# The gate and up products of four gated stages in Strassen's form, and dots that read their tokens from PSUM

### Which function is being tuned?

```python
D_MODEL, SEQ, D_FF = 1024, 256, 2816

def swiglu(h, w_gate, w_up, w_down):          # h: 256 x 1024
    return (jax.nn.silu(h @ w_gate) * (h @ w_up)) @ w_down

def second_block(x, ...):
    for i in range(DEPTH):                    # DEPTH = 2
        h = swiglu(rms_norm(x, g[0]), ffn_w_gate[i, 0], ffn_w_up[i, 0], ffn_w_down[i, 0])
        x = x + 0.5 * rms_norm(h, g[1])
        ...                                   # dilated attention (i = 0) or retention (i = 1)
        h = swiglu(rms_norm(x, g[4]), ffn_w_gate[i, 1], ffn_w_up[i, 1], ffn_w_down[i, 1])
        x = x + 0.5 * rms_norm(h, g[5])

def peer_block(xb, eb, gb):                   # 128 tokens, 128 picks each
    ub = jnp.take(u, eb, axis=0)
    hb = jax.nn.gelu(jnp.einsum('tkd,td->tk', ub, xb), approximate=False)
    vb = jnp.take(v, eb, axis=0)
    return jnp.einsum('tk,tkd->td', gb * hb, vb)
```

### What was edited?

A piece's product is taken as a 2 x 2 block product: tokens in two tiles of 128, the 1024 inner columns in two halves, the piece's columns in two halves of 128 each of gate and of up. Seven block products replace the eight (Strassen's scheme in Winograd's form), each of four f32 matmuls with 128 tokens stationary and 256 weight columns moving. VectorE makes four combinations of the token tiles once a stage (`row_sums`), and for each piece four of the weight quarters (`near_differences`, `far_difference`) and the sums of the products (`add_pairs`, `add_shared`, `add_mixed`). Hidden values come out with tokens on the partitions, so TensorE turns each piece by four transposes (`turn`), and ScalarE copies more. Down weights get a third slot, and the loop over pieces is written out. Pieces 0 to 3 of the first gated stage keep their form. Apart from that, the last 102 of the 512 dots read the tokens from two PSUM banks, into which ScalarE copies them.

```diff
         ffh = part(2, 2, SEQ)
-        ffs = part(2, 2, SEQ)
+        products = part(4, KD // 2, 2, P)
+        rowsums = part(4, KD // 2, P)
+        tokens = part(2, 2 * NT, 2 * P)
+        copies = part(2, 2, 2, 2 * P)
+        shared = part(2 * P)
+        wd3 = part(2, D)
...
+        def near(j):
+            return pb[:, 7 - 2 * (j % 2), :]
+
+        def far(j):
+            return pb[:, 6 - 2 * (j % 2), :]
+
+        def quarter(wk, kh, nh):
+
+            return wk[:, :, kh * (KD // 2):(kh + 1) * (KD // 2), nh * P:(nh + 1) * P]
+
+        def slot_view(s):
+            return w[:, s, :].rearrange("p (a k n) -> p a k n", a=2, k=KD)
+
+        def downs_of(j):
+            return wd[:, j % 3] if j % 3 < 2 else wd3
...
+                def tokens_of(t, kh):
+                    return lambda k: hT[:, kh * (KD // 2) + k, t * P:(t + 1) * P]
+
+                def combined(i):
+                    return lambda k: rowsums[:, i, k, :]
+
+                def product(o, half, rows, cols, first=False):
+
+                    for k in range(KD // 2):
+                        ins = nc.tensor.matmul(o[:, half * 2 * P:(half + 1) * 2 * P], rows(k), cols[:, :, k, :],
+                                               start=first and k == 0, stop=k == KD // 2 - 1, skip_group_check=True)
+                    return ins
+
+                def columns(i):
+                    return products[:, i].rearrange("p k a n -> p a k n")
+
+                def opening(j, between=None):
+
+                    s = used[j] = next_slot()
+                    n = filledw[s].add(32)
+                    mark.setdefault("pieces", []).append((s, n))
+                    pe.wait_ge(w_ready[s], n)
+                    product(near(j), 0, tokens_of(0, 0), quarter(slot_view(s), 0, 0), first=True)
+                    if between is not None:
+                        between()
+                    product(near(j), 1, tokens_of(0, 1), quarter(slot_view(s), 1, 0)).then_inc(first_summed, 1)
+
+                def mixing(j):
+
+                    z = z0 + j
+                    if j >= begin + 2:
+                        pe.wait_ge(hidden_ready, z - 1)
+                    pe.wait_ge(rows_combined, y + 2)
+                    pe.wait_ge(near_ready, 2 * z + 2)
+                    product(far(j), 0, combined(0), columns(0), first=True)
+                    product(far(j), 1, combined(1), columns(1)).then_inc(pair_summed, 1)
+
+                def closing(j):
+
+                    z = z0 + j
+                    pe.wait_ge(rows_combined, y + 4)
+                    pe.wait_ge(far_ready, 2 * z + 2)
+                    pe.wait_ge(first_copied, z + 1)
+                    product(near(j), 0, combined(2), columns(2)).then_inc(shared_summed, 1)
+                    pe.wait_ge(pair_copied, z + 1)
+                    product(far(j), 0, combined(3), quarter(slot_view(used[j]), 1, 1)).then_inc(w_free[used[j]], 1)
+                    product(far(j), 1, tokens_of(1, 1), columns(3)).then_inc(piece_summed, 1)
+
+                def turn(j):
+
+                    pe.wait_ge(hidden_tokens, z0 + j + 1)
+                    for h in range(2):
+                        for t in range(NT):
+                            c = (h * NT + t) * P
+                            ins = nc.tensor.transpose(far(j)[:, c:c + P], tokens[:, (z0 + j) % 2, NT * t + h, 0:P], ident)
+                    ins.then_inc(turned_back, 1)
+
...
+                def down(j):
+                    s = j % 3
+                    pe.wait_ge(wd_ready[s], filledwd[s].add(16))
+                    pe.wait_ge(hidden_ready, z0 + j + 1)
+                    down_of(j, range(NT), ffh[:, j % 2]).then_inc(wd_free[s], 1)
...
+                    opening(EARLY)
                     pe.wait_ge(act_pe, from_act.n + EARLY + 3)
-                    gate_up(EARLY, between=lambda: piece_turn(3, EARLY + 3))
-                    pe.wait_ge(act_pe, from_act.add(2 * EARLY))
+                    mixing(EARLY)
+                    piece_turn(3, EARLY + 3)
                     for j in range(2, EARLY):
-                        pe.wait_ge(wd_ready[j % 2], filledwd[j % 2].add(16))
-                        down_of(j, range(NT), hiddenT[:, j]).then_inc(wd_free[j % 2], 1)
-                    for j in range(EARLY + 1, NPIECE - 1):
-                        gate_up(j)
+                        pe.wait_ge(wd_ready[j % 3], filledwd[j % 3].add(16))
+                        if j == EARLY - 1:
+                            pe.wait_ge(act_pe, from_act.add(2 * EARLY))
+                        down_of(j, range(NT), hiddenT[:, j]).then_inc(wd_free[j % 3], 1)
+                        if j == 2:
+                            closing(EARLY)
+                    return EARLY + 1
...
+                def by_tile():
+
+                    tile_to_columns(0)
+                    columns_copied()
+                    pe.wait_ge(took[1], given[1].at() + 2)
+                    opening(0)
+                    opening(1, between=lambda: tile_to_columns(1))
+                    mark["tile1"].append(given[0].n)
+                    columns_copied()
+                    mixing(0)
+                    closing(0)
+                    mixing(1)
+                    closing(1)
+                    turn(0)
+                    opening(2)
+                    mixing(2)
+                    down(0)
+                    turn(1)
+                    closing(2)
+                    down(1)
+                    return 3
+
+                follow = by_tile() if started[0] else after_early()
+                started[0] = True
+                for j in range(follow, NPIECE):
+                    opening(j)
+                    mixing(j)
+                    turn(j - 1)
+                    closing(j)
+                    if j < NPIECE - 2:
                         down(j - 1)
-                    gate_up(NPIECE - 1)
-                    last_downs()
...
-                gate_up(1, between=first_hidden)
-                down(0, first=True)
-                with turns(pe, (NPIECE - 3) // 2, {filledw[0]: 32, filledw[1]: 32, filledwd[0]: 16, filledwd[1]: 16,
-                                                   from_dve: 4}):
-                    gate_up(2)
-                    down(1)
-                    gate_up(3)
-                    down(2)
-                gate_up(NPIECE - 1)
+                down(NPIECE - 3)
+                turn(NPIECE - 1)
                 last_downs()
...
                 row = urow[:, n % RING, :]
                 dve.wait_ge(u_ready[n % RING], 16 * (n // RING + 1))
-                V.tensor_tensor_reduce(out=row, in0=row, in1=xn[:, n // PICKS % NT, :], scale=1.0, scalar=0.0,
+                first = PICKS * (STAGES - 1) + BANKED
+                if n == first:
+                    dve.wait_ge(tokens_banked, 2)
+                V.tensor_tensor_reduce(out=row, in0=row, in1=xn[:, n // PICKS % NT, :] if n < first else pflat[:, 0:D],
+                                       scale=1.0, scalar=0.0,
                                        op0=ALU.mult, op1=ALU.add,
                                        accum_out=hdot[:, n // TOPK % 4, n % TOPK:n % TOPK + 1]).then_inc(u_used, 1)
 
...
+            def near_differences(z):
+
+                s, n = mark["pieces"][z]
+                wk = slot_view(s)
+                dve.wait_ge(w_ready[s], n)
+                if z:
+                    dve.wait_ge(pair_summed, z)
+                V.tensor_tensor(products[:, 0].rearrange("p k a n -> p a k n"), quarter(wk, 0, 1), quarter(wk, 0, 0),
+                                ALU.subtract).then_inc(near_ready, 1)
+                V.tensor_tensor(products[:, 1].rearrange("p k a n -> p a k n"), quarter(wk, 1, 1), quarter(wk, 0, 1),
+                                ALU.subtract).then_inc(near_ready, 1)
+
+            def far_difference(z, i):
+
+                s, n = mark["pieces"][z]
+                wk = slot_view(s)
+                if i == 0:
+                    if z:
+                        dve.wait_ge(piece_summed, z)
+                    dve.wait_ge(near_ready, 2 * z + 1)
+                    V.tensor_tensor(products[:, 2].rearrange("p k a n -> p a k n"), quarter(wk, 1, 1),
+                                    products[:, 0].rearrange("p k a n -> p a k n"), ALU.subtract).then_inc(far_ready, 1)
+                else:
+                    dve.wait_ge(far_ready, 2 * z + 1)
+                    V.tensor_tensor(products[:, 3].rearrange("p k a n -> p a k n"), quarter(wk, 1, 0),
+                                    products[:, 2].rearrange("p k a n -> p a k n"), ALU.subtract).then_inc(far_ready, 1)
+
+            def row_sums(y):
+
+                halves = [[hT[:, h * (KD // 2):(h + 1) * (KD // 2), t * P:(t + 1) * P] for h in range(2)] for t in range(NT)]
+                V.tensor_tensor(rowsums[:, 0], halves[1][0], halves[1][1], ALU.add).then_inc(rows_combined, 1)
+                V.tensor_tensor(rowsums[:, 1], halves[0][0], halves[1][0], ALU.subtract).then_inc(rows_combined, 1)
```

(211 more changed lines are left out.)

92 lines of the change are left out of this document (44 added, 48 removed), and 2 rows, old and new, of the table ACT_AT.

### What does the profiler show before the change?

The page is one execution under the profiler, slowest core; times in us unless marked ns, Lnnn a source line. Parts: engine busy times, 40 slices in busy tenths (PEclk is TensorE's granted clock), DMA queues, the critical chain, the costliest instruction groups (busy, mean ns, idle before and its releaser), DMA issues.

```text
span 3391.2 us, 29196 instructions
## 1 busy us (share of the span) xinstructions
PE 3055.9 (90%) x10448; PEld 1728.1 (51%) x10448; DVE 1323.7 (39%) x3253; ACT 581.8 (17%) x1388; POOL 1238.7 (37%) x1121
## 2 busy tenths in 40 slices
PE   7768988888888988778779989999999999999999
PEld 4334433343333433333225757776676776644676
DVE  3476755757558566656640022222001001221101
ACT  2122222222222222212210011111001002121100
POOL 1176776767767677777760000000000001100000
PEclk9888999989999899989999989999999999999999
DMA  6699999999999999999994455553544444433542
GB/s 213 213 384 350 405 405 405 381 364 403 405 405 403 364 384 399 397 403 372 353 337 137 149 128 131 131 130 104 178 157 159 146 157 149 137 135 126 179 150 99
DMA packets 436764, 883.85 MB, mean 261 GB/s; under 512 B 54475, under 2 KB 219115, under 8 KB 436508
## 3 DMA queue, kind: packets, MB, share of 16 engines
q0 software_dynamic: 150688, 549.37, 41.8%
q1 hardware_dynamic: 282864, 332.52, 30.2%
q10 hardware_dynamic: 3084, 0.31, 0.1%
HBM read 880.95 MB, written 1.16 MB: 260 GB/s over the span
## 4 chain that ended last, share of the span: by engine, by line
PE 62%; DMA 11%; POOL 11%; DVE 7%; issue 6%; ACT 1%; another core or an unknown queue 1%; POOLq 0%; DVEq 0%; SPq 0%; ACTq 0%
PE pb L1039 15%; PE pb L884 9%; DMA arena<-in_peer_v,arena 7%; PE pb L1059 6%; PE pb L491 5%; PE pb L631 5%; POOL arena L2578 5%; PE pb L1121 5%; POOL arena L2589 5%; DMA arena<-in_peer_u,arena 4%; PE pb L1133 2%; DVE arena L1735 2%; PE pb L510 2%; PE pb L687 1%; PE pb L548 1%
## 5 line engine op out<-in xcount | busy, mean ns | idle before, releaser
L884 PE MATMUL pb<-arena,hT 128*128 128x512 f32 x2016 | 984.6, 624 | 195.4 <-DMA arena<-in_peer_v,arena 153.4
L1735 DVE CUSTOM_DVE_ANT_0 arena<-arena,xn 128x1024 f32<-128x1024 f32 x512 | 627.6, 1233 | 457.0 <-DMA arena<-in_peer_u,arena 400.9
L884 PEld LDWEIGHTS pb<-arena,hT 128*128 128x128 f32 x2016 | 376.0, 197 | 729.7 <-issue 675.8
L2578 POOL DMA_INDIRECT arena<-in_peer_u,arena x512 | 579.9, 1133 | 214.9 <-issue 148.8
L2589 POOL DMA_INDIRECT arena<-in_peer_v,arena x512 | 566.0, 1106 | 242.6 <-issue 132.7
L2516 POOL TENSOR_TENSOR st<-st,mhalf 128x1 f32<-128x1 f32 (+1 forms) x46 | 34.2, 744 | 1627.1 <-DVE st L1360 1305.5
L1039 PE MATMUL pb<-hT,arena 128*128 128x256 f32 x2368 | 517.8, 379 | 0.0
L1039 PEld LDWEIGHTS pb<-hT,arena 128*128 128x128 f32 x2368 | 449.6, 190 | 76.8 <-issue 17.7
L631 PE MATMUL pb<-arena,hT 128*128 128x512 f32 x768 | 360.9, 615 | 22.8 <-ACT arena L2129 6.6
L1843 DVE TENSOR_TENSOR arena<-arena,pb 128x256 f32<-128x256 f32 x74 | 31.2, 422 | 718.6 <-ACT arena L2363 718.6
L631 PEld LDWEIGHTS pb<-arena,hT 128*128 128x128 f32 x768 | 147.9, 197 | 207.3 <-issue 181.3
(11 more groups left out here) (308 smaller groups left out, 2269.6 us busy)
## 6 DMA issues: line engine op xcount, KB each, us to landing
arena<-in_w_in SPq DMA_DIRECT2D x48, 1024.0 KB
arena<-in_ffn_w_gate SPq DMA_DIRECT2D x44, 1024.0 KB, 30.0
arena<-in_ffn_w_up SPq DMA_DIRECT2D x44, 1024.0 KB, 29.5
arena<-in_ffn_w_down SPq DMA_DIRECT2D x44, 1024.0 KB, 5.1
arena<-in_attn_w_in SPq DMA_DIRECT2D x72, 512.0 KB
arena<-in_peer_w_q SPq DMA_DIRECT2D x32, 1024.0 KB
arena<-in_ret_w_in SPq DMA_DIRECT2D x16, 2048.0 KB
arena<-in_w_out SPq DMA_DIRECT2D x16, 1024.0 KB
```

Of the source, the lines that this page charges most:

```text
L884: ins = nc.tensor.matmul(pb[:, 2 * t + half, :], diag[:, n % DIAGS, :], vrow[:, n % RING, half * CH:(half + 1) * CH], start=n % PICKS == 0 ...
L1735: V.tensor_tensor_reduce(out=row, in0=row, in1=xn[:, n // PICKS % NT, :], scale=1.0, scalar=0.0, op0=ALU.mult, op1=ALU.add, accum_out=hdot ...
L2578: G.indirect_dma_start(out=urow[:, n % RING, :], out_offset=None, in_=table_u, in_offset=bass.IndirectOffsetOnAxis(ap=eid[:, u % 4, k:k + ...
```

### How fast was the old version?

| | |
|---|---|
| median of 3 runs | 3407.42 us (3406.59 to 3409.91) |
| the profiled execution | 3393.02 us, span 3391.2 us |
| PE busy | 3055.9 us (90%), 10448 matmul instructions |
| weight loads (PEld) | 1728.1 us (51%) |
| DVE busy | 1323.7 us (39%) |
| ACT busy | 581.8 us (17%) |
| POOL busy | 1238.7 us (37%) |
| granted TensorE clock, mean | 0.966 |
| the chain that ended last, by engine | PE 62%, DMA 11%, POOL 11%, DVE 7%, issue 6% |
| the gate and up products in it (L1039) | 15%, 2368 instructions, 74 groups that ended in a signal |
| the down products in it (L1059) | 6%, 512 instructions |

### Did it help?

The edit saved 1.7% of the run time.

The kernel took 3349.61 us (median of 4 runs, 3338.13 to 3350.49) against 3407.01 us before (4 runs, 3399.56 to 3409.91): 57.4 us less, a ratio of 0.9831 with a 95% interval of 0.9813 to 0.9849. The forecast was 3364 us with a range from 3353 to 3380 us, so the time came out 3.4 us under the range.

A forecast was written before the change was run, and what follows sets the result against it. TensorE was taken to set the time in the gated stages: 42.5 us over 37 pieces plus 6 us for three first pieces, 48.6 us, less about 5 us at stage starts, gave 3364 us, range 3353 to 3380 us.

The forecast's parts named there:

- TensorE sets the time, and a matmul that goes away comes off almost whole: Gated stages: TensorE busy throughout at clock 1.00; a piece's 64 gate and up instructions become 56, 1.75 us less.
- 1.15 us less a piece: Gated stages: 1.75 us less matmul minus 0.6 us for four new transposes, over 37 pieces 42.5 us.
- the first piece of a stage: First piece of three stages: 12.25 us replace 32 instructions of 512 columns at 14.3 us; 2.05 us less, 6 us in all.
- What VectorE does more is hidden: Gated stages: added VectorE work, estimated 7.5 us a piece, lies on idle engines under 19 us of TensorE's work.
- the way in which the time would have come out at 3460 us: Two 1.284 us differences block TensorE in each of 40 pieces: 103 us more against 49 less; slower had chance 0.04.
- About 5 us lost at the starts of the stages: Stage starts: less slack for token combinations before the third product and far differences before the fifth; about 5 us over four stages.
- the sum, 48.6 us less 5: Gated stages: 42.5 us from 37 pieces and 6 us from three first pieces, less about 5 us for stage starts.
- The dots that read PSUM won't show, and the range: Dots bring nothing, as DMA paces them: VectorE waited 94.6 us for gathered rows ahead of 89 dots; range 3353 to 3380 us.

### Why the time fell, and why more than forecast

The main cause is that TensorE has eight matmul instructions fewer in each piece of the gated stages, and that nothing else paces a piece. A piece fell from 20.68 to 19.39 us, TensorE being busy all through it before and after, and the four gated stages became 43.6 us shorter. With one block product added back to each piece, and all else left as changed, a piece took 21.12 us, 1.73 us more, which is the product's own length. With the products changed and the dots left as they were, the kernel took 42.2 us less than before (34 to 48 us by the ratio's interval).

*TensorE sets the time, and a matmul that goes away comes off almost whole.* Right: 1.73 us of the product's own length for one product in mid stage.

*1.15 us less a piece.* A little low: 1.29 us. The eight instructions came to 1.73 us against a forecast of 1.75, but the four transposes cost 0.44 us from start to start, not the 0.6 us of their busy time, which reaches 0.16 us past the next start. The other way round for the first piece of a stage: its 32 instructions of 512 columns were priced by a busy time of 14.3 us, but take some 13.8 us from start to start, so 12.1 us in their place bring about 1.7 us and not 2.05.

*What VectorE does more is hidden.* Right in mid stage: VectorE's operations of a piece add up to 7.4 us in the trace (four combinations of 1.22 us, three operations of 0.69, one of 0.42; the forecast had 7.5), of which 6.9 us are left where overlaps count once. With the first two combinations computed twice over, 2.4 us more in every piece, the piece stayed at 19.39 us. So the way in which the time would have come out at 3460 us, with the combinations in TensorE's path, did not occur.

*About 5 us lost at the starts of the stages.* Too little: about 9 us. At 1.29 us a piece for 37 pieces and 1.7 us for each of the three first pieces, the stages would have fallen by 53 us; they fell by 43.6, the first one by all of its 9.0. What was not foreseen is that the new order wants the weights of the second piece sooner, before the second tile of tokens is turned. TensorE's timeline at the start of the second gated stage (in brackets the idle time before, and what ended it), first two lines of the kernel before:

```profile
2372.43 1.04 PE L591 MATMUL pb<-tab,xn 128*128 128x128 f32 x8
...
2390.89 7.07 PE L1039 MATMUL pb<-hT,arena 128*128 128x256 f32 x32
```

and the changed kernel:

```profile
2362.85 1.04 PE L621 MATMUL pb<-tab,xn 128*128 128x128 f32 x8
2365.49 3.69 PE L1012 MATMUL pb<-arena,hT 128*128 128x256 f32 x16 [1.61 <-DMA arena<-in_ffn_w_up]
2371.66 2.74 PE L1012 MATMUL pb<-arena,hT 128*128 128x256 f32 x8 [2.48 <-DMA arena<-in_ffn_w_up]
2374.19 1.92 PE L621 MATMUL pb<-tab,xn 128*128 128x128 f32 x8
```

The second piece is begun 8.8 us after the first transposes (2371.66 against 2362.85), where the kernel before began it after 18.5 us, and waits 2.48 us for its weights. In the third stage it is the second tile's norm that ends a wait of 1.78 us there, and the last stage waits 2.59 us for the weights:

```profile
2595.01 1.10 PE L621 MATMUL pb<-tab,xn 128*128 128x128 f32 x8 [1.78 <-DVE xn L1436]
...
3127.99 1.99 PE L1012 MATMUL pb<-arena,hT 128*128 128x256 f32 x8 [2.59 <-DMA arena<-in_ffn_w_up]
```

In all, TensorE's waits in these three stages went from 2.47, 2.32 and 2.20 us to 4.33, 3.75 and 4.77, which is 5.9 us of the 9. Another 1.7 us went to TensorE's clock, in the second stage alone: behind its two waits the mean granted clock was 0.72 from 2371.66 to 2374.19 us and 0.50, the lower of the two levels, from there to 2375.90, and the same eight instructions took 2.74 us that took 1.99 in the last stage, and the eight transposes behind them 1.92 us against 1.04; there the clock stayed at 1.00 behind waits of 1.79 and 2.59 us. With the products changed and the dots left as they were, the fall came in the last stage and not in the second, and these took 222.5 and 221.6 us where the changed kernel has 221.0 and 223.1. What decides whether it comes is not shown here, nor where the remaining 2 us go. With one block product added back, TensorE's waits in the three stages were 7.8 us and not 12.9 and the clock did not fall, and the second block grew by 62 us and not by 69.

That the sum, 48.6 us less 5, gave the 43.6 us of the stages is luck: the piece was priced 0.14 us too low, 37 times, and the starts some 4 us and the three first pieces 1 us too favourably.

*The dots that read PSUM won't show, and the range.* This is the step that failed. The forecast put the first block's part of the change at nothing, because the last dots wait for gathered rows, and named no spread between runs for its range of 3353 to 3380 us. The kernel was 57.4 us faster in the first comparison and 51.8 us in a second one (44 to 58), not about 43.5. The second block can't hold the difference: its length was 1607.1 and 1607.0 us in two traces with the old products, and 1563.4, 1562.0 and 1562.5 us in three with the new ones. So some 14 us of the 57.4 lie in the first block, and there are two parts to it. One is the dots: with them alone changed the kernel took 3.1 us less (from 6.8 us less to 1.7 us more), and in two other pairs of kernels that differ in nothing else the medians lay 9.6 and 6.6 us apart in the same direction. From the start of the first of the last 102 dots to the end of the first block the traces show 323.0, 323.0 and 323.2 us with the tokens in SBUF, and 322.0, 318.2, 322.6, 319.7 and 324.3 us with them in PSUM, 1.7 us less on average. They are worth a few microseconds; whether 2 or 10 is not settled. The other is spread: up to that dot the first block has the same operations in all eight traces but for two copies of the tokens, and that dot began between 1448.4 and 1478.3 us. The kernel before took 3384 to 3403 us in 17 runs on one chip, which is wider than the 11 us from the forecast down to the lower end of its range. How the 14 us of the first comparison divide between the two parts stays open.

### What carries over to other kernels?

Where one engine is busy all through a stage at full clock and the others are at a few per cent, work may be moved to the others at several times its size, if its results still come before they are wanted: here 1.29 us of TensorE a piece (a product of 1.73 us, less 0.44 us of transposes) were bought with 7.4 us of VectorE's work, and a third more of that still cost nothing in mid stage. Price such a change from start to start in the timeline, and look at the stage's start by itself, because a new order of products wants weights and operands at other times, and its waits can cost granted clock besides. And when a gain of 1% is forecast, take the spread of the parts that are not touched into the range, by their length in several traces.

### What did the runs show of the hardware?

The dots of 128 x 1024 take the same time with one operand in PSUM (1.220 us) as with both in SBUF (1.234 us, and 1.225 us for the last 102 of the kernel before), but GpSimd's gathers beside them became shorter. The lines of GpSimd's gathers in the stretch of the last dots, in the kernel before (1454 to 1740 us), with the products alone changed (1452 to 1740 us), in the changed kernel (1455 to 1740 us), and with the dots alone changed (1465 to 1745 us):

```profile
L2578 POOL DMA_INDIRECT arena<-in_peer_u,arena x99 | 110.4, 1115 | 30.5 <-issue 30.5
L2589 POOL DMA_INDIRECT arena<-in_peer_v,arena x99 | 106.7, 1078 | 38.8 <-issue 23.8 <-PE pb L884 10.5 <-remote 4.5
```

```profile
L2757 POOL DMA_INDIRECT arena<-in_peer_v,arena x100 | 111.8, 1118 | 42.0 <-issue 24.4 <-PE pb L914 12.6 <-remote 4.9
L2746 POOL DMA_INDIRECT arena<-in_peer_u,arena x100 | 104.4, 1044 | 30.5 <-issue 30.5
```

```profile
L2767 POOL DMA_INDIRECT arena<-in_peer_v,arena x100 | 94.0, 940 | 59.9 <-issue 27.6 <-remote 17.5 <-PE pb L914 14.8
L2756 POOL DMA_INDIRECT arena<-in_peer_u,arena x99 | 93.5, 945 | 38.0 <-issue 28.3 <-DVE arena L1797 9.3 <-remote 0.5
```

```profile
L2590 POOL DMA_INDIRECT arena<-in_peer_u,arena x99 | 93.5, 945 | 36.0 <-issue 31.1 <-DVE arena L1740 4.9
L2601 POOL DMA_INDIRECT arena<-in_peer_v,arena x99 | 93.2, 941 | 57.5 <-issue 27.1 <-PE pb L886 16.4 <-remote 13.7
```

A gather took 1.04 to 1.12 us of GpSimd with the dots on SBUF and 0.94 us with them on PSUM, and the four other traces lie with these by where their dots read (1.06 to 1.10 us, and 0.94 to 0.95). The Trainium skill, "GPSIMD Engine Reference", Specifications, says that GpSimd shares its SBUF interfaces with VectorE and contends with VectorE instructions that have two SBUF inputs. The trace agrees: the gather fell by 0.10 to 0.18 us where the dot has one SBUF input in place of two. GpSimd was busy some 30 us less in that stretch, but idle for nearly as much more, and the rows came hardly sooner: the DMA share was 0.98 to 0.99 there in all four traces, and the stretch to the first block's end 1.7 us shorter on average. That the shorter gathers are what the dots' few microseconds come from is likely, but not shown.
